# The low-query pass of the attention scores on 64-row halves of TensorE's array

**Profile.** How to read it: one execution, slowest core, us unless ns; L and a number is a source line. 1 busy time by engine, 2 the same in 40 slices (tenths; PEclk the granted TensorE clock), 3 DMA queues, 4 the chain that set the end, 5 groups by cost and what they waited for, 6 DMA issues and landing times.

```text
span 1118.3 us, 15287 instructions
## 1 busy us (share of the span) xinstructions
PE 1044.4 (93%) x5857; PEld 910.3 (81%) x5857; DVE 597.3 (53%) x1153; ACT 450.6 (40%) x761; POOL 204.6 (18%) x291
## 2 busy tenths in 40 slices
PE   5999999999998788998898987999999999999996
PEld 4789879999998666787777765888888899998884
DVE  4544221113323578888888736444778755565213
ACT  4331121110033457777666513222366655563101
POOL 2111469000004244331311100000112000000000
PEclk9999999999999689999999966999999999999999
DMA  8362002211124000000002621222411011141222
GB/s 282 117 200 96 21 1 47 58 39 38 39 57 151 1 1 1 1 2 1 1 11 67 213 89 56 95 85 71 137 38 39 27 50 39 37 152 62 93 81 80
DMA packets 64566, 74.81 MB, mean 67 GB/s; under 512 B 13793, under 2 KB 48657, under 8 KB 64494
## 3 DMA queue, kind: packets, MB, share of 16 engines
q1 hardware_dynamic: 61902, 70.77, 19.9%
q0 software_dynamic: 2496, 3.04, 0.8%
q10 hardware_dynamic: 96, 0.03, 0.0%
HBM read 62.19 MB, written 16.34 MB: 70 GB/s over the span
## 4 chain that ended last, share of the span: by engine, by line
PE 76%; DVE 12%; ACT 5%; issue 5%; POOL 1%; DMA 0%; SPq 0%; DVEq 0%; POOLq 0%; ACTq 0%
PE ps L1417 70%; PE ps L1421 6%; DVE region_w L2251 3%; ACT region_w L1230 2%; ACT p_hl L1238 2%; DVE p_hl L2276 1%; DVE region_w L2405 1%; DVE region_w L2407 1%; DVE w_outa_lo L2341 1%; DMA region_w<-in_x_prompt 0%; DVE gated_w L2287 0%; POOL acc L1073 0%; DVE region_w L2424 0%; POOL acc L1075 0%; DVE region_w L2418 0%
## 5 line engine op out<-in xcount | busy, mean ns | idle before, releaser
L1417 PE MATMUL ps<-h1T_hi,w_c_hl 128*128 128x352 f32 x768 | 149.9, 328 | 2.7 <-DVE h1T_lo L2326 1.5
L1417 PE MATMUL ps<-hT_hi,w_fm_hl 128*128 128x352 f32 x768 | 145.5, 324 | 1.5 <-DVE region_w L2045 1.5
L1421 PE MATMUL ps<-ident,region_w 128*128 128x128 f32 (+2 forms) x730 | 116.4, 288 | 18.3 <-ACT region_w L1230 7.6
L1417 PEld LDWEIGHTS ps<-h1T_hi,w_c_hl 128*128 128x128 f32 x768 | 128.9, 190 | 4.8 <-ACT region_w L1384 1.7
L1421 PEld LDWEIGHTS ps<-ident,region_w 128*128 128x128 f32 (+2 forms) x730 | 94.1, 149 | 44.2 <-DVE p_hl L2276 6.6
L1417 PEld LDWEIGHTS ps<-hT_hi,w_fm_hl 128*128 128x128 f32 x768 | 127.4, 188 | 2.0 <-issue 2.0
L2276 DVE TENSOR_TENSOR p_hl<-ps,p_hl 128x512 fp32r<-128x512 f32 x132 | 90.9, 689 | 47.6 <-ACT p_hl L1238 46.2
L1238 ACT CAST p_hl<-ps 128x512 fp32r<-128x512 f32 x132 | 77.4, 586 | 75.0 <-PE ps L1421 74.0
L1417 PE MATMUL ps<-p_hl,v_hl 128*128 128x512 f32 x264 | 95.2, 443 | 7.1 <-DVE p_hl L2276 4.5
L1230 ACT ACTIVATE region_w<-region_w,negm 128x640 f32<-128x640 f32 (+7 forms) x128 | 94.1, 737 | 7.2 <-DVE negm L2251 6.3
L2251 DVE CUSTOM_DVE_ANT_0 region_w<-ps,region_w 128x640 f32<-128x640 f32 (+7 forms) x128 | 88.5, 700 | 4.9 <-PE ps L1417 4.5
(11 more groups left out here) (311 smaller groups left out, 1834.6 us busy)
## 6 DMA issues: line engine op xcount, KB each, us to landing
region_w<-in_x_prompt SPq DMA_DIRECT2D x16, 512.0 KB, 3.8
region_w<-in_w_in_c SPq DMA_DIRECT2D x16, 512.0 KB, 3.9
region_w<-in_w_in_a SPq DMA_DIRECT2D x12, 512.0 KB, 3.8
rel_rows_dram<-rel_line_dram SPq DMA_DIRECT2D x8, 576.0 KB, 12.8
region_y<-in_w_in_a SPq DMA_DIRECT2D x8, 512.0 KB, 6.9
region_w<-rel_rows_dram SPq DMA_DIRECT2D x16, 256.0 KB, 5.3
region_w<-in_w_out_a SPq DMA_DIRECT2D x2, 2048.0 KB, 12.7
x_dram<-region_w SPq DMA_DIRECT2D x8, 512.0 KB, 2.6
```

The costliest lines, as they stand in the source:

```text
L1417: return nc.tensor.matmul(out, l, r, start=start, stop=stop, skip_group_check=True)
L1421: return nc.tensor.transpose(out, x, ident[0:k, 0:k])
```

**Timings so far.**

| | us |
|---|---|
| median of 3 runs | 1122.17 |
| lowest, highest | 1116.68, 1123.67 |
| span of the profiled execution | 1118.3 |
| TensorE matmul busy | 1044.4 (93%) |
| TensorE weight loads busy | 910.3 (81%) |
| VectorE busy | 597.3 (53%) |
| ScalarE busy | 450.6 (40%) |
| GpSimd busy | 204.6 (18%) |

**Reference program.**

```python
# selected keys: all 16 blocks of 64 fit into N_SEL = 16, so every earlier key counts
s_s = jnp.einsum('btghd,bgtkcd->bghtkc', qg, k_s).astype(f32) * scale + b_s
p_s = jax.nn.softmax(s_s.reshape(B, NSA_KV_HEADS, HPG, Tb, n_key), axis=-1)
...
# window keys: at most 512 back, so up to five blocks of 128
s_w = jnp.einsum('btghd,bkgd->bghtk', qg, kw).astype(f32) * scale
s_w = s_w + jnp.transpose(tab[rel_bucket(jnp.maximum(d_w, 0))], (2, 3, 0, 1))
p_w = jax.nn.softmax(jnp.where(ok_w, s_w, NEG), axis=-1)
```

**Patch.** The high pass splits the keys into two nearly equal halves, each with its own PSUM bank. The low pass becomes one matmul on 64 rows for each half: the first half of the keys is read from `k_dup`, a copy of the key's high part on the rows where `k_hl` has the low part; the second from `k_hl` as before. `q_l0` holds the query's low part on both halves of the rows. Units of one block have only the second half. The bias for far keys, a matmul with `ident_r`, moves between the passes.

```diff
+def key_halves(kind, i):
+    blocks = key_cols(kind, i)[0] // P
+    return blocks // 2 * P, (blocks - blocks // 2) * P
...
+        k_dup = sb("k_dup", [P, 512 + WCOLS])
...
             pool.wait_ge(fm_done, LAST)
-            for g in range(KVH):
-                other = slice((1 - g) * HD, (2 - g) * HD)
-                if g:
-                    pool.wait_ge(q_zero, g)
-                pool.memset(q_l0[other, :, g * HPG:(g + 1) * HPG, :].bitcast(F32), 0.0).then_inc(q_zero, 1)
-            pool.wait_ge(q_zero, 2)
...
                     pool.tensor_tensor(q_l0[gp, n % 2, hs, :], qT[gp, :, tok(n)], q_hh[gp, n % 2, hs, :].bitcast(F32),
+                                       ALU.subtract)
+                    pool.tensor_tensor(q_l0[other, n % 2, hs, :], qT[gp, :, tok(n)], q_hh[gp, n % 2, hs, :].bitcast(F32),
                                        ALU.subtract).then_inc(q_lo, 1)
...
             def k_high(b, kT):
                 for g in range(KVH):
-                    gp = slice(g * HD, (g + 1) * HD)
+                    gp, other = slice(g * HD, (g + 1) * HD), slice((1 - g) * HD, (2 - g) * HD)
+                    nc.scalar.copy(k_dup[b][other, :], kT[gp, 0:k_dup[b].shape[1]])
                     nc.scalar.copy(k_hl[gp, b, g, :], kT[gp, 0:SEQ]).then_inc(k_hi_own, 1)
...
                         g, b = h // HPG, 0 if kind == "s" else 1
-                        for part, q in enumerate((q_hh, q_l0)):
-                            for a in range(0, cols, 512):
-                                w = min(512, cols - a)
-                                m = mm(ps[:, slot + a // 512, 0:w], q[:, i % 2, h, :],
-                                       k_hl[:, b, g, first + a:first + a + w], part == 0, part == 1)
+                        gp, other = slice(g * HD, (g + 1) * HD), slice((1 - g) * HD, (2 - g) * HD)
+                        n1, n2 = key_halves(kind, i)
+                        halves_of = [(ps[:, slot, 512 - n1:512], first, n1, other, k_dup[b])] if n1 else []
+                        halves_of.append((ps[:, slot + 1, 0:n2], first + n1, n2, gp, k_hl[:, b, g, :]))
+                        for out, c0, w, _, _ in halves_of:
+                            mm(out, q_hh[:, i % 2, h, :], k_hl[:, b, g, c0:c0 + w], True, False)
                         if cols == WCOLS and kind == "w":
                             pe.wait_ge(far_ready, 1)
-                            m = mm(ps[:, slot, 0:P], ident_r, far_r, False, True)
+                            mm(ps[:, slot, 512 - n1:512 - n1 + P], ident_r, far_r, False, False)
+                        for out, c0, w, own, k_own in halves_of:
+                            m = mm(out, q_l0[own, i % 2, h, :], k_own[own, c0:c0 + w], False, True)
                     m.then_inc(scores_done, 1)
...
-                        src = flat[:, slot * 512:slot * 512 + cols]
+                        at = (slot + 1) * 512 - key_halves(kind, i)[0]
+                        src = flat[:, at:at + cols]
...
-    nc = _bacc.Bacc("TRN2", target_bir_lowering=False, num_devices=1)
+    nc = _bacc.Bacc("TRN2", target_bir_lowering=False, num_devices=1, dynamic_dma_scratch_size=8192)
```

More of the change, by code:

```diff
@@ L464, in build @@
         gated = [view(region_q, 6 * TOK + 2 * P, HPG, 2, HD), gated_w[:, :, :, :]]
+        k_dup = sb("k_dup", [P, 512 + WCOLS])
+        k_dup = [nc.alloc_sbuf_tensor_at(f"k_dup{b}", [P, n], F32R, offset=nc.sbuf_base - 4 * (512 + WCOLS) + 4 * at)
+                 for b, at, n in ((0, 0, 512), (1, 512, WCOLS))]
         two_i = sb("two_i", [P, HD])
@@ L538, in build @@
         q_dup = sem("q_dup")
-        q_zero = sem("q_zero")
         far_ready = sem("far_ready")
@@ L1643, in _ @@
             pe.wait_ge(k_lo, 4)
-            pe.wait_ge(q_zero, 2)
             for what, n in steps:
```

**Predicted.** TensorE was taken to do most of the attention stage's ordering, its time counting roughly half. Borders of 31 us less 15 us saved gave 16 us, half on the path: plus 8 us, 1130 us, between 1112 and 1146 us.

**Outcome.** Change in run time: +2.0%.

| | before | after |
|---|---|---|
| median, us | 1122.92 (4 runs) | 1144.54 (4 runs) |
| lowest, highest, us | 1116.68, 1124.41 | 1137.02, 1148.13 |
| ratio, 95% interval | | 1.0195 [1.015, 1.024] |
| span of the profiled execution, us | 1118.3 | 1143.1 |
| TensorE matmul busy, us | 1044.4 | 1079.6 |

A forecast was written before the change was run, and what follows sets the result against it.

The forecast's parts named there:

- The saving: Low pass in the attention stage: halves side by side remove 224 of 528 blocks at 0.068 us each, 15 us.
- the pair of borders: Each of 128 score units leaves the full-array shape and comes back: 0.24 us per unit, 31 us of TensorE time.
- the way back: Return to full-array loads after a unit's low pass: the next load was expected to follow with no visible gap.
- counting TensorE's time at half: Attention stage: TensorE does most but not all of the ordering, so roughly half its added time counts, 8 of 16 us.
- what was called off the path and put at nothing: One more GpSimd subtraction per group and four ScalarE copies under the projection: claimed off the path, adding no time.
- The split, left unpriced: Units of two to four blocks issue twice as many matmuls per pass, each with its own weight load; no size given.
- a tile of slack for its own reader: The added GpSimd subtraction runs a tile ahead of its use, so it was counted as off the path.

**Why the prediction had the direction right and the size wrong.**

The forecast was slower, 1130 us, and the range held the 1144.54 us near its upper end; but the loss was 22 us, not 8. A score unit below is one head's scores for 128 queries, in two passes; a border is a change between matmuls on all 128 rows and on 64.

**The main cause: the low pass on 64 rows pays at both of its borders, because weights are no longer loaded under the matmuls before them.** With nothing changed in the kernel before but the rows of the low pass, 128 to 64, the time went from 1121.0 to 1145.4 us. At the full clock the loads of a 64-row pass in the changed kernel come after 0.07 to 0.37 us of idle that no other engine explains (median 0.13; 0.36 in a unit of 8 blocks), and the full-array loads behind it after 0.18 us (median; 0.24 in that unit); before, they started 0.20 to 0.23 us ahead of their matmuls, under running ones. From its first matmul to the first one behind the next product, a unit of 8 blocks went from 1.47 to 1.63 us with the change and to 1.87 us with 64 rows alone. With the low pass back on all rows and all else of the change kept, the idle times vanished, the unit took 1.47 us and the kernel 1132.1 us, ratio 1.0115 to the kernel before where the change had 1.0195. So of the 22 us, 9 (by the ratios) to 12 (by the medians) belong to the 64 rows, with what the overlap of the halves gives back already taken off. The Trainium skill, "TensorEngine Tiling (Array Packing)", Tiling Modes, Key Properties, states that changing the tiling mode drains TensorE; these idle times agree.

**The saving was there, and sized about right.** The prediction let the halves run side by side, for 15 us in all at 0.068 us per block. They start at the same moment (633.48 us both). At a unit of 8 blocks the low pass of 64 rows took 0.66 us in one piece after the other and 0.42 us side by side, 0.24 us for four blocks of 128 keys, 0.06 us each. The Trainium skill says in the same section that different tiles can load weights and multiply in parallel, and this trace agrees. The saving is smaller than the price of the two borders: in that unit 0.24 us against 0.40 us.

**The first term that was mis-sized is the pair of borders, and in it the way back.** The prediction priced the pair at 0.24 us, 0.21 us in and 0.03 us out, from one 32-row load whose matmul was only 24 columns long. With 64 rows alone the pair cost 0.37, 0.28 and 0.40 us of TensorE's time in units of 4, 5 and 8 blocks, and loads on the way back waited 0.19 us (median). An estimate from these: 128 pairs come to 36 to 51 us, not 31. Of that, 24 us showed, half to two thirds, so counting TensorE's time at half was not far off. With the halves side by side 0.13 to 0.27 us a unit was left, 17 to 35 us by the same estimate, where the prediction had 16.

**The second is what was called off the path and put at nothing.** The second subtraction on GpSimd, the copies on ScalarE and the rest of the work around the scores, without 64 rows and without the split, cost a ratio of 1.0092 [1.0045, 1.014], some 10 us. The split, left unpriced, added nothing that was resolved (1132.1 us with it, ratio 1.0115). The subtraction alone took the kernel from 1117.2 to 1128.1 us (ratio 1.0073 [1.004, 1.011]), some 4 to 5 us of it at an equal clock. It has a tile of slack for its own reader, as the prediction said, but the sums of the branches stand behind it on GpSimd, and one transpose on TensorE waited 0.89 us for them that had not waited before. By what way the rest comes is not shown.

**Small units lost most, and most of that goes with the clock.** With the change kept out of units of one to four blocks the kernel took 1128.4 us, so they carry 16 of the 22 us. The prediction left out that where they run the granted clock is low: in the first 90 us of the stage TensorE ran about 27 us at 1.2 GHz before and about 47 us after. With the 64 rows alone it was about 40 us, with the split and all rows 34 us, and with the small units on all rows 27 us again. Four transposes in a row took 0.85 us at the lower level (398.11 to 398.96 us in the kernel before) and 0.43 us at the full clock (407.28 to 407.71 us). At an equal clock little of the 16 us is left: without the change in small units, five runs at a mean granted clock of 0.968 lie 10 to 14 us above the kernel before at 0.968 and 0.969, and the changed kernel's one run at 0.960 lies 12 to 13 us above the kernel before at 0.960.

The shares measured one at a time (2.3% for the 64 rows, 0.9% for the added work) don't add up to the 2.0% together: the first was measured without the overlap of the halves, which gives some of it back. That waits of one also hide those of the other is likely, and not shown.

What stays open is why the clock stays longer at the lower level after small changes of the program. It accounts for much of the added work's price: one run of it at a mean granted clock of 0.968 took 1119.6 us, the five at 0.959 to 0.962 took 1127.9 to 1132.0 us.

**What to carry to other kernels.**

A pass on half of the array's rows saves columns and pays for leaving and re-entering the full-array shape: count the changes of shape, at 0.28 to 0.40 us the pair at the full clock here, before counting columns. In a unit of 8 blocks that was 0.40 us, more than two halves of 512 keys gave back (0.24 us). To keep many such matmuls together would spread the price; no run here tried it. Before work on an engine with slack is called off the path, look at what stands later in that engine's own order and who waits for it. And compare runs at an equal mean granted clock before giving a difference of under 1% to a piece of work.

**What the runs showed that was not expected.**

The same kernel's runs differ by how long the clock stays at the lower level: in 34 runs of the kernel before, those with a mean granted clock of 0.968 or 0.969 took 1114.6 to 1117.6 us, those at 0.960 took 1123.7 to 1125.2 us. At 0.960 the changed kernel took 1137.0 us (one run), 12 us more than the kernel before at the same clock; its other three runs, at 0.953 to 0.955, took 1144.2 to 1148.1 us. So, as far as one run can tell, about half of the measured 22 us shows at an equal clock, and the rest goes with a longer stretch at 1.2 GHz. What here made the clock fall in one run and not in another, no run shows.
